# A two-layer diffusion trunk on eight cores: differential attention with P as the stationary operand, and the banks of the other attentions in turn

## The chip, the cores and the metric

One Trainium2 chip, all 8 cores; each core computes one sample of a batch of 8 and exchanges nothing with the others. The metric is the device time of the slowest core in microseconds, from launch to the end. Each core has TensorE (matmul and weight load), VectorE, ScalarE, GpSimd and SyncE, which here only issues DMAs.

## The reference

Two layers over 2048 latent tokens (a grid of 32 rows of 64) and 256 context tokens, width 1024. Each layer: RMS norm with a shift and scale from the conditioning vector, two kinds of attention side by side, an output projection with a gated residual, then a SwiGLU FFN (hidden 2816) with a gated residual.

```python
# layer 0: 8 heads of latent attention over all 2304 keys, 8 heads of neighbourhood attention (8 x 16 window + context)
# layer 1: 8 heads of windowed GQA (+-128 tokens + context, sink logit), 4 heads of differential attention over all keys
def diff_attend(q, k, v, lam, scale):
    s = jnp.einsum('bqhcd,bkhcd->bhcqk', q, k).astype(jnp.float32) * scale   # c = 2 maps a head, d = 64
    p = jax.nn.softmax(s, axis=-1)
    w = (p[:, :, 0] - lam * p[:, :, 1]).astype(v.dtype)
    return jnp.einsum('bhqk,bkhe->bqhe', w, v)                              # e = 128
o_d = rms_norm(o_d, p['diff_subln_g']) * (1 - lam_init)
o = jnp.concatenate([o_c, o_d], axis=-1) @ p['w_out']
```

## The kernel before

All activations are kept feature by token, in chunks of 512 tokens (0 to 3; chunk 4 is the 256 context tokens). One arena of SBUF is shared by phase. Eight phases run in order: `P0a` (norm 1 and the latent attention's projections), `A0a` (latent attention), `P0b` (neighbourhood projections), `A0b` (neighbourhood attention, output projection, norm 2), `F0` (FFN), `P1` (projections of layer 1), `A1` (GQA, then differential attention, output projection, norm), `F1` (FFN). Between phases that are not in `FLOW` every engine waits for the others (`begin`, `end`).

The order of the work is written out: `proj_items` lists the items of a projection phase, `attn_steps` the steps of an attention phase with side work beside a step and a list `late` of the group that ends at a step. Every engine walks the same list with a lag of its own, strictly in order. In an attention step k TensorE issues the scores of one key block for a pair of heads (or the two maps of one differential head) into one of two pairs of banks (0/1, 2/3; L783), then the side work of step k, then PV of step k-3. ScalarE takes the exp of both 512-column halves in one instruction (L962). The values' matmuls (L808) accumulate over the key blocks of a group in banks 4 and 5, always the same. In the first three attentions V carries a block of ones, so a bank holds the values and the denominators; after a group VectorE copies them out (`evacuate`, L1231 and L1232), takes a reciprocal (or ScalarE Ln and Exp) and multiplies. In the differential attention V has 128 columns, so two more matmuls with an all-ones matrix (L813) put the denominators into banks 6 and 7. The result is feature by token; its sum of squares over 128 features takes a matmul (step `sln`), and the output projection takes whole steps (`op`, L755) in the score banks. In the neighbourhood attention the output projection is side work (`opx`, L722) in banks 6 and 7, in halves of four matmuls; `nsx` sums the squares for norm 2. The modulation slabs of the conditioning (`ada`, L698) are side work as well, from a ring of three buffers that GpSimd's queue fills (L1476).

Names of lines in the rows: L625 to L650 projections; L668 to L684 sums of squares; L689 the rotation of rope; L863 gate and up, L874 down projection; L924 ScalarE's square; L947/L949 Ln and Exp of a norm; L1131, L1148, L1191 rope's cosine, sine and final product on VectorE, L1422 its sum on GpSimd; L1228 copies of the differential banks; L1293 the residual; L1305 norm 2 on VectorE and L1467 its shift on GpSimd; L1443 the shift of norm 1 on GpSimd; L1459 the rotary parts of q and k times their norm, 32 partitions each, on GpSimd. x of a chunk is loaded whole (L1565) once the norm of the chunk before has read it.

## Time and profile before

| | us |
|---|---|
| median of 3 runs (2953.7 to 3166.48) | 2955.34 |
| the profiled execution | 2953.94 |
| its span, first to last instruction of the slowest core | 2952.4 |
| busy: TensorE matmul / weight load | 2491.9 / 1030.2 |
| busy: ScalarE, VectorE, GpSimd | 1415.1, 969.5, 636.1 |

The longest of the three runs, 3166.48, is a disturbed one. The cores' spans lie between 2933.4 and 2952.4 us at mean granted clocks of 0.902 to 0.910. Matmuls are pipelined, so their mean duration in the profile (0.38 us at 512 columns) is longer than their distance (0.216).

### The profile page before, as it was taken

The page shows a single profiled execution, that of the slowest core. Times are in us where ns is not written, and L with a number is a line of the kernel's source. Part 1 is how long each engine was busy: PE and PEld are TensorE (multiplying, and loading weights), DVE is VectorE, ACT ScalarE, POOL GpSimd, SP SyncE. Part 2 cuts the span into 40 slices and gives each one's busy share as a digit, 9 for nine tenths or more (in the row PEclk, how much of TensorE's full clock was granted, in tenths as well). Part 3 has the DMA queues.
Part 4 walks back from the last instruction along what each step waited for, and adds up shares of the span by engine and source line. Part 5 has one row for each costly group of instructions (what it writes and reads, how often), then busy time and mean ns, then how long its engine had stood idle before and what let it go on. Part 6 is the DMA issues. An engine that isn't in the chain of part 4 may idle for free.

```text
span 2952.4 us, 39554 instructions; the slowest of 8 cores (2933.4 to 2952.4 us)
## 1 busy us (share of the span) xinstructions
PE 2491.9 (84%) x11986; PEld 1030.2 (35%) x11986; DVE 969.5 (33%) x1515; ACT 1415.1 (48%) x1966; POOL 636.1 (22%) x711
## 2 busy tenths in 40 slices
PE   2555789897877759999999996789898888999999
PEld 1111233333322224664444442222323233444444
DVE  1454232322365632221222564551222122211111
ACT  1464678786765511221221775668686774110100
POOL 4777221100111161110111444300011014100000
PEclk9666789899888879999999997659999999999999
DMA  8310563203322279211106202450010116811010
GB/s 144 100 51 16 71 100 44 43 15 127 72 70 79 79 157 172 72 54 55 43 29 153 69 23 44 60 106 1 29 43 36 44 65 118 160 65 61 15 54 29
DMA packets 146148, 204.23 MB, mean 69 GB/s; under 512 B 9632, under 2 KB 96032, under 8 KB 145952
## 3 DMA queue, kind: packets, MB, share of 16 engines
q0 software_dynamic: 58752, 73.82, 16.7%
q1 hardware_dynamic: 87200, 127.89, 13.1%
q8 instruction: 112, 1.84, 0.3%
q14 instruction: 84, 0.69, 0.1%
HBM read 221.46 MB, written 54.00 MB: 93 GB/s over the span
## 4 chain that ended last, share of the span: by engine, by line
PE 71%; DVE 8%; issue 7%; POOL 5%; ACT 5%; DMA 4%; DVEq 0%; another core or an unknown queue 0%; ACTq 0%; POOLq 0%; SPq 0%
PE ps L863 21%; PE ps L808 12%; PE ps L874 11%; PE ps L783 10%; PE ps L647 4%; PE ps L813 3%; PE ps L755 2%; DVE arena L1232 2%; POOL arena L1467 2%; PE ps L722 2%; PE ps L650 2%; DMA arena<-h_n 1%; DVE arena L1231 1%; DMA arena<-ada 1%; DMA arena<-xin 1%
## 5 line engine op out<-in xcount | busy, mean ns | idle before, releaser
L962 ACT ACTIVATE arena<-ps 128x1024 bf16<-128x1024 f32 (+5 forms) x856 | 763.4, 929 | 319.3 <-PE ps L783 313.4
L808 PE MATMUL ps<-arena 128*128 128x512 bf16 (+5 forms) x1712 | 542.3, 395 | 136.2 <-DVE arena L1232 108.3
L863 PE MATMUL ps<-arena 128*128 128x512 bf16 (+1 forms) x3168 | 649.3, 367 | 6.0 <-DVE arena L1389 2.8
L783 PE MATMUL ps<-arena 64*128 64x512 bf16 (+6 forms) x1712 | 416.6, 398 | 67.9 <-ACT arena L962 20.9
L863 PEld LDWEIGHTS ps<-arena 128*128 128x128 bf16 x3168 | 309.6, 98 | 343.6 <-issue 7.9
L1467 POOL TENSOR_SCALAR arena<-arena,mod 128x512 bf16<-128x512 f32 (+1 forms) x112 | 170.6, 1536 | 1117.4 <-DVE arena L1305 1117.4
L1090 ACT ACTIVATE arena<-ps 128x512 bf16<-128x512 f32 (+1 forms) x198 | 113.4, 573 | 618.4 <-PE ps L863 611.3
L874 PE MATMUL ps<-arena 128*128 128x512 bf16 (+1 forms) x1584 | 326.5, 369 | 5.4 <-DMA arena<-wd 5.4
L1389 DVE TENSOR_TENSOR arena<-ps,arena 128x512 bf16<-128x512 f32 (+1 forms) x198 | 130.8, 662 | 490.1 <-PE ps L863 461.9
L808 PEld LDWEIGHTS ps<-arena 128*128 128x128 bf16 x1712 | 136.8, 102 | 361.2 <-issue 297.5
L783 PEld LDWEIGHTS ps<-arena 64*128 64x128 bf16 (+1 forms) x1712 | 110.6, 98 | 392.7 <-issue 381.3
L1293 DVE SCALAR_TENSOR_TENSOR arena<-ps,mod,arena 128x512 f32<-128x512 f32 (+1 forms) x144 | 102.2, 719 | 415.9 <-PE ps L874 272.4
L874 PEld LDWEIGHTS ps<-arena 128*128 128x128 bf16 x1584 | 155.5, 98 | 175.2 <-issue 8.2
L647 PE MATMUL ps<-arena 128*128 128x512 bf16 (+1 forms) x776 | 172.7, 368 | 15.0 <-DMA arena<-h_n 13.3
L813 PE MATMUL ps<-arena,mats_s 128*128 128x512 bf16 x576 | 172.4, 381 | 0.0
L1476 POOL DMA_DIRECT2D arena<-ada x192 | 101.7, 606 | 311.4 <-PE ps L698 297.0
L1231 DVE COPY arena<-ps 64x512 f32<-64x512 f32 (+1 forms) x112 | 72.8, 650 | 268.8 <-PE ps L808 267.1
L924 ACT ACTIVATE arena<-ps 128x512 bf16<-128x512 f32 (+1 forms) x162 | 90.0, 556 | 125.1 <-PE ps L625 47.6
L1305 DVE SCALAR_TENSOR_TENSOR arena<-arena,modA 128x512 f32<-128x512 f32 (+1 forms) x112 | 98.1, 891 | 53.9 <-POOL arena L1467 28.4
L722 PE MATMUL ps<-arena 128*128 128x512 bf16 (+1 forms) x320 | 87.6, 410 | 29.2 <-DVE arena L1293 20.5
L1422 POOL TENSOR_TENSOR arena<-arena 128x512 f32<-128x512 f32 x64 | 87.3, 1365 | 109.0 <-DVE arena L1148 107.7
L647 PEld LDWEIGHTS ps<-arena 128*128 128x128 bf16 x776 | 74.5, 99 | 94.1 <-issue 23.0
(112 smaller groups left out, 2023.4 us busy)
## 6 DMA issues: line engine op xcount, KB each, us to landing
arena<-ada POOLq DMA_DIRECT2D x192, 128.0 KB, 5.5
arena<-xin SPq DMA_DIRECT2D x8, 2048.0 KB, 11.1
h_n<-arena SPq DMA_DIRECT2D x16, 1024.0 KB, 6.0
arena<-h_n SPq DMA_DIRECT2D x16, 1024.0 KB, 6.6
x_mid<-arena SPq DMA_DIRECT2D x32, 512.0 KB, 2.8
arena<-x_mid SPq DMA_DIRECT2D x8, 2048.0 KB, 10.5
arena<-wd POOLq DMA_DIRECT2D x44, 256.0 KB, 50.8
arena<-wg POOLq DMA_DIRECT2D x48, 192.0 KB, 18.8
```

Source lines behind the costliest of these rows:

```text
L647: ins = e.matmul(pb[b][:, 0:N], m['wi'][k][:, col:col + 128], m['h'][sl][:, k, 0:N], start=(k == 0), stop=(k == 7))
L722: ins = e.matmul(pb[b][:, 0:N], m['wo'][:, k, d * 128:(d + 1) * 128], rhs, start=(k == 0), stop=(k == 7))
L783: ins = e.matmul(pb[b + j][:, 0:hi - lo], lhs, rhs, start=True, stop=True)
L808: ins = e.matmul(pb[4 + j][:, lo:hi], lhs, P[:, j, 0:hi - lo], start=(i == 0), stop=last)
L813: ins = e.matmul(pb[6 + j][:, lo:hi], mt('one'), P[:, j, 0:hi - lo], start=(i == 0), stop=last)
L863: ins = e.matmul(pb[b][:, 0:N], m[w][gi][:, k, fo:fo + 128], h[:, k, 0:N], start=(k == 0), stop=(k == 7))
L874: ins = e.matmul(pb[b][:, 0:N], m['wd'][f][:, d * 128:(d + 1) * 128], m['act'][f][:, 0:N], start=(f == 0), stop=(f == NF - 1))
L962: e.activation(m['PT'][PTS[key]][:, :, 0:hi - lo], pair[SLOT[key]][:, :, 0:hi - lo], AF.Exp, scale=96 ** -0.5 if kind == 'mla' else 0.125) ...
L1090: e.activation(m['sg'][f % 2][:, 0:N], pb[b][:, 0:N], AF.Silu).then_inc(FREE_A[b].h, FREE_A[b].up((st, c, f)))
L1231: e.tensor_copy(m['val'][i][o, 0:N], pb[4 + j][o, 0:N])
L1389: e.tensor_tensor(m['act'][f][:, 0:N], pb[b][:, 0:N], m['sg'][f % 2][:, 0:N], ALU.mult).then_inc(FREE_D[b].h, FREE_D[b].up((st, c, f)))
L1467: e.tensor_scalar(h[:, b, 0:N], m['tmp'][b % 2][:, 0:N], Bc(b), None, ALU.add).then_inc(HB.h, HB.up((st, c, b)))
```

## The change

The diff rewrites more than one part. What it does, by phase:

- All attentions but the differential: `pv_bank` gives groups banks 4/5 and 6/7 in turn; side work goes to the pair that is not in use (`side_banks`), after the steps 5 and on; after the last group it has six banks.
- `P0a`: x is loaded in four parts, squared in four parts into the buffer of h, and the norm's eight blocks (`nb`) are spread among the items of the chunk before. The rotary parts of four heads are multiplied in one instruction of 128 partitions (`qp`, `kp`) after a sum of squares of their own, and placed by DMA. Values are copied by VectorE. The first modulation is loaded by rows, 1 MB a DMA, and summed in one bank.
- `P0b`, `P1`: the last chunk's value items stand at the end; `P0b`'s h for chunk 4 is loaded during `A0a`.
- `A0b`: x comes in four pieces, each as soon as its two blocks are normed and stored; the output projection of the chunk before stands in the first three groups, `nsx` in the fourth.
- `A1`: GQA's steps carry filler matmuls (`fil`), the slabs start at group 4; of the constants 768 columns are kept. Differential attention as below; its output projection is side work `opx` in bank 7. At the end the first halves of seven output blocks are summed in banks 0 to 6 before the last head is ready.
- `F0`: the down projection of the first chunk runs hidden block by hidden block into all eight banks, and waits for its weights in four groups.

```diff
+def pv_bank(st, g):
+    return 4 if g[0] == 'dif' or GI[st][g] % 2 == 0 else 6
...
-    dq, dk, dv = at(29.5, (4, S)), at(99, (4, T)), at(171.5, (18, 512))
+    dq, dk, dv = at(29.5, (4, S)), at(99, (4, T)), at(171.5, (18, 4, 129))
...
         def beside(st, x):
+            if x[0] == 'fil':
+                b = SB[st][x]
+                fill((b,), None)
+                del held[b]
+                e.matmul(pb[b], mt('one'), mats[:, 0:512], start=True, stop=True)
+                return
+            if x[0] == 'trn':
+                _, c, h = x
+                fill((7,), (st,) + x)
+                e.wait_ge(DIF.h, DIF[st, 'dif', c, h, 'b'])
+                for i in range(4):
+                    ins = e.matmul(pb[7][:, i * 128:(i + 1) * 128], AM[st]['onb'][:, i, :], mt('idn'), start=True, stop=True)
+                ins.then_inc(FULL[7].h, FULL[7].up((st,) + x))
+                return
...
+            B = pv_bank(st, s[1:4])
+            if kind == 'dif':
+                for r in range(8):
+                    b, o = 4 + r // 3, r % 3 * 129
+                    if i == 0 and r % 3 == 0:
+                        fill((b,), (st,) + s[1:4])
+                    ins = e.matmul(pb[b][:, o:o + 129], P[:, r % 2, r // 2 * 128:(r // 2 + 1) * 128], dv[:, mk, g, :],
+                                   start=(i == 0 and r % 3 == 0), stop=(last and r in (2, 5, 7)))
+                ins.then_inc(PVD.h, PVD.up(key))
+                return
             for j in range(2):
-                if kind == 'dif':
-                    lhs = dv[:, mk, g * 128:(g + 1) * 128]
...
-                ins = e.matmul(pb[4 + j][:, lo:hi], lhs, P[:, j, 0:hi - lo], start=(i == 0), stop=last)
-            if kind == 'dif':
-                if i == 0:
-                    fill((6, 7), ((st,) + s[1:4], 'den'))
-                for j in range(2):
-                    ins = e.matmul(pb[6 + j][:, lo:hi], mt('one'), P[:, j, 0:hi - lo], start=(i == 0), stop=last)
+                ins = e.matmul(pb[B + j][:, lo:hi], lhs, P[:, j, 0:hi - lo], start=(i == 0), stop=last)
...
         def group(st, g):
+            if kind == 'dif':
+                raw, few, on, sq = m['raw'], m['few'], m['on'], m['sqo']
...
+                e.reciprocal(few[:, 0:8], raw[:, :, 128]).then_inc(DIF.h, dif('r'))
...
+                e.tensor_scalar(few[:, 16:20], _view(few, 1, [[2, 4]]), lamt[:, 0:1], None, ALU.mult).then_inc(DIF.h, dif('l'))
+                e.tensor_tensor(on, _view(raw, 0, [[258, 4], [1, 128]]), _view(few, 0, [[2, 4], [0, 128]]), ALU.mult).then_inc(DIF.h, dif(0))
...
+                e.tensor_tensor(sq, _view(raw, 129, [[258, 4], [1, 128]]), _view(few, 16, [[1, 4], [0, 128]]), ALU.mult).then_inc(DIF.h, dif(1))
...
+                e.tensor_tensor(on, on, sq, ALU.add).then_inc(DIF.h, dif('o'))
...
+                e.tensor_tensor(sq, on, on, ALU.mult).then_inc(DIF.h, dif('s'))
...
+                e.tensor_reduce(few[:, 8:12], sq, AX.X, ALU.add).then_inc(SQO.h, SQO.up(key))
+                return
...
+            for i in range(4):
+                ins = stt(m['onb'][:, i, :], m['on'][:, i, :], m['few'][:, 12 + i:13 + i], m['sub'], ALU.mult, ALU.mult)
+            ins.then_inc(DIF.h, DIF.up((st,) + g + ('b',)))
...
+            elif kind in ('qp', 'kp'):
...
+                e.tensor_tensor(m['pk'][i][:, 0:N], rp[:, 0:N], R[:, 0:N], ALU.mult).then_inc(PF.h, PF.up(q))
...
+                    for n, h in enumerate((0, 2, 1, 3)):
+                        e.dma_start(out=(q0 if kind == 'qp' else k0)[64:96, 4 * j + h, t0:t0 + N], in_=m['pk'][i][32 * n:32 * n + 32, 0:N]
...
+                    for j in range(4):
+                        if p is not None:
+                            e.wait_ge(NX.h, NX[st, p, 2 * j + 1])
+                            e.wait_ge(XSP[j].h, XSP[j][st, p])
+                        e.dma_start(out=m['x'][:, 2 * j:2 * j + 2, 0:CH[c][1]], in_=chunk(src, c, 2 * j, 2 * j + 2)).then_inc(XP[j].h, XP[j].up((st, c)))
```

In the differential group VectorE's seven instructions follow one another, each behind a wait for the one it reads. ScalarE's Ln and Exp of the 4 sums stand eight steps after the group's last, the norm ten (`dif_norm`), the turning matmuls at step 12 of the next group (`trn`), and the copy of bank 7 into the mix right after.

## Rows read from the trace of the kernel before

**Rows 1.** Windows by stage: engines' busy time (x instructions), granted clock, DMA share, GB/s

```profile
0.00:293.00 293.00, 134.54 (x534) 47.62 (x535) 118.08 (x174) 129.69 (x220) 196.95 (x181) 0.73 0.34 78
293.00:680.00 387.00, 321.12 (x1632) 128.38 (x1630) 126.37 (x138) 281.24 (x296) 71.70 (x129) 0.85 0.37 55
...
791.00:1093.00 302.00, 208.86 (x958) 71.92 (x956) 169.57 (x316) 153.10 (x219) 79.79 (x97) 0.80 0.36 95
1627.00:1819.00 192.00, 165.69 (x856) 75.60 (x853) 112.39 (x169) 139.45 (x263) 83.85 (x60) 0.96 0.11 35
1819.00:1990.00 171.00, 128.68 (x683) 36.35 (x682) 84.03 (x207) 106.58 (x155) 42.35 (x80) 0.62 0.55 90
1990.00:2466.00 476.00, 429.15 (x1950) 142.66 (x1948) 103.69 (x141) 352.64 (x396) 39.24 (x25) 0.99 0.10 34
2466.00:2491.00 25.00, 16.23 (x65) 6.68 (x65) 8.71 (x13) 6.22 (x8) 21.56 (x42) 0.80 1.00 177
```

The columns behind the length are TensorE, its weight load, VectorE, ScalarE and GpSimd.

**Rows 2.** The page's groups of instructions, PV and a weight load

```profile
L808 PE MATMUL ps<-arena 128*128 128x512 bf16 (+5 forms) x1712 | 542.3, 395 | 136.2 <-DVE arena L1232 108.3
...
L783 PEld LDWEIGHTS ps<-arena 64*128 64x128 bf16 (+1 forms) x1712 | 110.6, 98 | 392.7 <-issue 381.3
```

**Rows 3.** ScalarE in time, latent attention, one group: start, length

```profile
522.96 1.02 ACT L962 ACTIVATE arena<-ps 128x1024 bf16<-128x1024 f32 x1 [2.98 <-PE ps L783]
524.66 16.35 ACT L962 ACTIVATE arena<-ps 128x1024 bf16<-128x1024 f32 x17 [0.68 <-PE ps L783]
544.02 1.02 ACT L962 ACTIVATE arena<-ps 128x1024 bf16<-128x1024 f32 x1 [3.00 <-PE ps L783]
```

**Rows 4.** ScalarE and TensorE in time, differential attention

```profile
2008.99 1.02 ACT L962 ACTIVATE arena<-ps 128x1024 bf16<-128x1024 f32 x1 [0.27 <-PE ps L783]
2010.28 1.02 ACT L962 ACTIVATE arena<-ps 128x1024 bf16<-128x1024 f32 x1 [0.27 <-PE ps L783]
...
2014.67 0.38 PE L808 MATMUL ps<-arena 128*128 128x512 bf16 x1 [0.62 <-DVE arena L1228]
```

**Rows 5.** TensorE in time, projections of layer 1, 128-column matmuls

```profile
1700.83 0.61 PE L650 MATMUL ps<-arena 128*128 128x128 bf16 x8
1701.27 1.89 PE L647 MATMUL ps<-arena 128*128 128x512 bf16 x8
```

**Rows 6.** The chain of waits around F0: start, length

```profile
1054.94 37.77 DMA arena<-h_n
...
1170.91 5.06 another core or an unknown queue
...
1279.92 17.27 PE ps L863 x80
```

**Rows 7.** All engines in time, end of P1 and start of A1

```profile
1810.71 0.69 DVE L1191 TENSOR_TENSOR arena<-arena 128x512 bf16<-128x512 f32 x1 [1.57 <-POOL arena L1422]
1818.82 1.03 PE L783 MATMUL ps<-arena 64*128 64x512 bf16 x4 [11.91 <-POOLq L488]
...
1830.10 0.35 PE L698 MATMUL ps<-cTb,arena 128*128 128x2 bf16 x8 [7.98 <-DMA arena<-ada]
```

**Rows 8.** Who waited for whom, 790 to 1093: us, times, longest

```profile
PE ps L808 <- DVE arena L1232: 38.9, 35, 4.9
DVE arena L1293 <- DMA arena<-xin: 32.8, 4, 21.2
```

**Rows 9.** Groups of instructions by form, 90 to 289

```profile
L1459 POOL TENSOR_TENSOR arena<-arena 32x512 bf16<-32x512 f32 x64 | 80.6, 1259 | 21.0 <-ACT arena L949 12.7 <-POOL arena L1422 0.6
...
L1443 POOL TENSOR_SCALAR arena<-arena,mod 128x512 bf16<-128x512 f32 x24 | 39.5, 1664 | 0.7 <-POOL arena L1422 0.7
...
L949 ACT ACTIVATE arena<-arena 128x512 f32<-128x512 f32 x43 | 27.1, 630 | 3.9
L947 ACT ACTIVATE arena<-ps 128x512 f32<-128x512 f32 x43 | 25.4, 591 | 6.4 <-PE ps L668 3.2 <-PE ps L682 2.4 <-PE ps L678 0.6
```

**Rows 10.** Window in F1, columns as in rows 1

```profile
2566.00:2576.00 10.00, 10.00 (x48) 4.57 (x47) 1.98 (x3) 0.60 (x1) 0.00 (x0) 1.00 0.09 32
```

701 lines of the change are left out of this document (421 added, 280 removed).

## Prediction

> **What bounds the kernel now.** I read the per-stage windows first [rows 1]. No engine is full outside the two FFN stages; each attention or projection stage is held by hand-offs. The costliest hand-off is in the page [rows 2]: the PV matmul (L808) stands 108 us behind the last copy out of its two banks (L1232). The stream of ScalarE in the latent attention shows how it looks [rows 3]: 17 exps run at a pitch of (16.35 - 1.02)/16 = 0.958 us, then the engine is idle 3.0 and 0.68 us. From exp 522.96 to 544.02 a head pair takes 21.06 us for 18 key blocks, where 18 x 0.958 = 17.24 would do. The differential attention is different: one exp each 1.29 us with a gap of 0.27 us before it [rows 4], so TensorE's six 512-column matmuls are the bound, and the wait for the banks there is 0.62 us.
>
> **Prices.** A 512-column matmul at the 2.4 GHz level: 80 in 17.27 us [rows 6], 0.2159 us. Eight 128-column matmuls, each with its own weight load, start at 1700.83 and the next group at 1701.27 [rows 5]: 0.44 us, 0.055 each.
>
> **Part 1, latent attention (293 to 680).** PV alternates between banks 4/5 and 6/7, so the next pair fills while VectorE copies. Nothing is added to the copy. 16 pairs x (17.24 + 0.06) = 277 us. The four 2-block context groups come between the first pairs; with two sets the third group can still meet a copy: 4 x (1.1 + 1.0) = 8. First group until the clock is at 2.4 GHz: 4. Head 1, tail as before 8.4 (last PV, four copies at 0.69, a reciprocal of 3.4, the product). Sum 299 against 387: **88 saved**, in which are the 10 us of waiting for the first modulation slab (ada now starts at the second pair) and the 5.5 us load of h, now issued before the stage ends. The ada blocks cost as before; a block stays inside the 0.958. Bounds: 75 to 100.
>
> **Part 2, differential attention (1990 to 2466).** Per key block the two 512-column PV and two all-ones matmuls (4 x 0.2159 = 0.86) become eight of 129 columns (0.44). With scores, 0.43 + 0.44 = 0.87, the same load as the latent attention's four, so ScalarE's loop of 0.958 becomes the bound. Chunk 0: 72 x 0.958 = 69 plus 4 x 1.2 for the single set of banks 4 to 6 (three copies of about 0.5 us, of which the first is waited for) = 74. Chunks 1 to 3 also carry the output projection of the chunk before, in halves of four matmuls beside a step: each makes a step of 1.73 us against 0.96, and with two score slots ScalarE loses 0.8 each time: 18 x 0.8 = 14. So 3 x (74 + 14) = 264. Sum 338 against 476: **138 saved**. VectorE gets three copies, reciprocal, two small scalings, four 512-wide operations, a reduction, four 128-wide norms and the copy of the turned tile: about 6.6 us per pair at 0.69 us per 512 columns, beside 17; its chain from last PV to the sum of squares is 1.7 + 0.3 + 4 x 0.69 + 0.6 = 5.4 us, and ScalarE asks for it seven blocks into the next pair (6.3 us): covered. TensorE waits for the norm at block 12 (11.5 us): covered by 4 us. Four turning matmuls cost 0.22 per pair, inside the 0.8 steps. If that cover were gone: 1 us per pair, 16. Nearest row for the operation that the trace does not have, 129 columns onto P as weights, is the 128-column row [rows 5]; from the other side stands a matmul paced by its whole load, 98 ns in the page's mean [rows 2] against 55. I take 55: it is a stream of load and matmul pairs too.
> The trace has 55 ns per matmul at 128 columns [rows 5] and 216 ns at 512 [rows 6]. The Trainium skill ("TensorE: Matmul & The Clock Gate", Back-to-back issue gap) speaks against this part: in a real stream of load and matmul pairs it gives about 81 ns at 128 columns and 131 at 512. By these the eight short matmuls (0.65 us) would cost more than the four long ones (0.52). The measurement decides; at 81 ns beside the measured 216 a block would be 1.08 us, and the stage some 37 us longer than my sum.
>
> **Part 3, windowed GQA (1819 to 1990).** Alternating banks, ada slabs from group 4 on, and a filler matmul (512 columns, result unused) in most steps. The first 8 us go: TensorE waited for the slab at 1830.10 with the score slots full [rows 7]. Then 160 us for 16 groups, 10 each, at a granted clock of 0.62, mostly the 1.2 GHz level [rows 1]. At 2.4 GHz TensorE needs 4 x 2432 columns = 4.1 us a group plus 1.0 for fillers, ScalarE 6 us (107 busy / 16 = 6.7 [rows 1]), VectorE 5.3. Full clock all the time would give 7.2; at 1.2 GHz all the time fillers would make it 10.2. I take 8: 128 us, plus 2 for the head: **41 saved** of 171, bounds 5 to 58.
>
> **Part 4, neighbourhood attention (791 to 1093).** Copies waited for: 38.9 us; x load waited for: 32.8 [rows 8]. The load comes in pieces as soon as two blocks are normed, and the first residual stands later. The banks go as in part 1. What is late next is VectorE: 169.6 busy [rows 1], unchanged, some 10.7 us per pair of the long chunks, held in bursts by GpSimd (8 norm blocks at 1.54). I price context 9, chunks 40, 51, 51, 45: 196, where 12, 47, 72, 70 and 56 passed. Tail from the last PV to F0's first matmul: h took 37.8 us [rows 6], since the weights of F0 (54 blocks of 0.5 MB in f32) went in at the same time; h is still issued behind PV, but x is in front of it no longer, and six banks instead of two take the last output projection: 45 becomes about 36. Sum 232 of 302: **70 saved**, bounds 45 to 90.
>
> **Part 5, first projection (0 to 293).** GpSimd is the bound: 64 products of 32 partitions at 1.26 us (80.6) and 24 shifts at 1.66 in 199 us [rows 9]. The change packs four heads into one product of 128 partitions (16 per chunk become 4, saving 15 us of the 48 per chunk), places them by DMA (16 issues per chunk on SP's queue, some 8 us, behind them only loads that are two chunks early), loads x in parts, squares in parts, interleaves the norm. It adds four sums of three matmuls a chunk, with a Ln and an Exp each: ScalarE per chunk 4.2 + 8.3 + 2 + 15 x 1.22 = 33 us (square sums at 0.59, Ln 0.59, Exp 0.63 [rows 9]); v copies go to VectorE (28 us a chunk). TensorE has 94 matmuls a chunk, 20 us at one level and 40 at the other; the clock was 0.73 here. Pitch 39 for 48.5: 3 x 9.5 = 28; chunk 0's early load: 10; tail 58 to 45: 13: **50 saved**, bounds 25 to 70. The modulation by row blocks (8 DMAs of 1 MB for 32) moves the same bytes and I cost it at nothing; GpSimd's 17 us of issues lie under the transfer, and were they all shown, they would be worth 5.
>
> **Part 6, the rest.** P1 ends with the values: the chain of the last rope (to 1811.4) and the 7.4 us from there to the first score [rows 7] come to lie beside 8 us of matmuls: **11**, bounds 0 to 14. P0b likewise **3**. F0's first down projection goes by hidden block into eight banks and starts on the first weights: the wait of 5.06 [rows 6]: **5**. A1's tail holds seven half sums ready in banks 0 to 6: 8 us earlier, but the DMA engines are full until about 2567 [rows 10] with F1's weights and its down projection began at 2569, so 6 come back as a wait: **2**. The ones column of V, the 768 kept columns of constants, the piecewise wd semaphores: nothing, off the path; should ScalarE's copies into the 129-wide rows go at half rate, 10 us.
>
> **Sum:** 88 + 138 + 41 + 70 + 50 + 11 + 3 + 5 + 2 = 408. The span of 2952.4 becomes 2544; the profiled run took 2953.9, that is 1.5 more, and the median shown is 2955.3, 1.4 above that. Forecast 2546.
>
> **Rivals.**
> (A) My forecast, its own range 2490 to 2605. Chance 0.62.
> (B) P as weights is paced by the load: 98 ns instead of 55, a block 0.43 + 0.78 = 1.21, the stage 288 x 1.21 + 48 + 16 = 412, that is 74 more: 2620. For: every weight load in the page is 98 ns [rows 2], and P is new each time. Against: [rows 5] has eight fresh loads in 0.44. Chance 0.11.
> The 81 ns of the skill's section named above lie between, and would give 2583.
> (C) The clock stays down: fillers do not lift GQA (30 of the 41 lost), and the one set of banks lets it fall after each differential pair (2 us each, 32), as it did in the latent attention, where after the copies a step took 1.7 us; and 15 in the neighbourhood stage: 2623. For: 0.62 in GQA. Against: 0.99 in the differential stage with waits for the same banks [rows 1, 4]. Chance 0.12.
> (D) The stages reach the busiest engine: projection pitch 33, neighbourhood 25 less, GQA 7.2: 2546 - 18 - 10 - 25 - 13 = 2480. Against: strict order on four engines has cost 20% all over this trace. Chance 0.13.
> (E) Slower than before. Eight short matmuls a block, with loads that hide nothing, hold TensorE at 1.2 GHz in the differential stage: 2 x 0.43 + 8 x (0.107 + 0.098) = 2.5 us a block, 722 + 64 = 786 for the stage, 310 more than today, while the other parts give 270: 2992. It decides from 2.37 us a block, where (476 + 270 - 64)/288 stands. Against it both rows of prices. Chance 0.02.
> That alternating banks don't do what they are for could be so where a copy itself comes late: VectorE is held by the reciprocal and by norms. It would show as waits for the same line, and its price is in C.
>
> **How the numbers follow.** The range reaches to B, C and D: 2470 to 2635; outside are E and their edges, about 0.14. A measurement of this kernel tells about 2% from no change, 59 us. Faster by more: A to D less a hundredth for two of them together, 0.97; within 2%: that hundredth; slower: E, 0.02.
>
> **What would show it.** PV in A0a without a wait for L1232's copy, pairs at 17.3; the differential stage at about 338 with ScalarE the busiest and exps at 0.96; eight 129-column matmuls in 0.44; GQA's clock above 0.8; H of P0a's chunks 39 apart; F0 beginning near 882. I would be wrong through many small shares: parts 3 to 5 are prices for order, not for work.

## The result, and the profile after

The changed kernel takes 2727.2 us, the kernel before 2953.7: a ratio of 0.923 (95% interval 0.921 to 0.925). The forecast was 2546 with a range of 2470 to 2635, so the direction was right, the time lies outside the range, and 227 us were saved where 408 were forecast. The profile shows the slowest core, core 4, with a span of 2725.7. All times are those of runs in which both dies of the chip ran alike, as medians where there are several (kernels 5 and 12 of the experiments have one each).

Names of lines in the rows of the changed kernel: L851 scores; L1064 their exp; L885 PV, and L874 PV of the differential attention; L1318 and L1319 the copies out of the PV banks, L1313 those of the differential attention; L1078 and L1080 ScalarE's Ln and Exp of the denominators; L1405 the masks; L774 a modulation block; L692 projections; L1564 the shift of norm 1; L1547 the sum of rope; L940 gate and up, L966 down projection; L1411 the residual; L1695, L1699 and L1711 the load of x, the load of h and the store of h. In the kernels of the experiments the numbers are shifted by a few lines.

By stage, in the order of the columns of [rows 1]:

```profile
0.00:282.20 282.20, 148.61 (x585) 52.28 (x595) 125.89 (x188) 142.36 (x257) 115.18 (x98) 0.78 0.38 90
282.20:607.00 324.80, 290.75 (x1602) 117.58 (x1634) 126.70 (x138) 278.15 (x296) 68.31 (x129) 0.95 0.45 64
...
714.80:990.50 275.70, 189.69 (x942) 71.54 (x960) 167.10 (x316) 151.66 (x220) 89.28 (x108) 0.86 0.41 104
...
1520.80:1709.20 188.40, 164.52 (x845) 75.58 (x861) 113.06 (x170) 140.81 (x263) 86.95 (x61) 1.00 0.12 36
1709.20:1876.50 167.30, 125.31 (x716) 39.65 (x729) 80.18 (x205) 104.56 (x153) 42.33 (x80) 0.75 0.57 92
1876.50:2217.20 340.70, 309.69 (x3123) 186.48 (x3148) 144.27 (x275) 290.14 (x336) 34.45 (x21) 0.99 0.11 39
2217.20:2262.20 45.00, 16.13 (x68) 6.74 (x70) 14.96 (x26) 4.64 (x6) 37.43 (x66) 0.75 0.90 178
```

| stage | before | after | saved | forecast |
|---|---|---|---|---|
| first projection (P0a) | 293 | 282 | 11 | 50 |
| latent attention (A0a) | 387 | 325 | 62 | 88 |
| P0b | 111 | 108 | 3 | 3 |
| neighbourhood, to F0's first matmul (A0b) | 302 | 276 | 27 | 70 |
| F0 | 534 | 530 | 4 | 5 |
| P1 | 192 | 188 | 3 | 11 |
| windowed GQA | 171 | 167 | 4 | 41 |
| differential | 476 | 341 | 135 | 138 |
| last PV to F1's first matmul, and F1 | 25 + 461 | 45 + 463 | -22 | 2 |

The sum is 227. The largest line of the table came out, and two of the smallest (P0b, F0); nearly all of the miss lies in the parts that only reorder work. The waits that took the place of the old ones can be read off.

**Latent attention.** ScalarE in time, beside [rows 3]:

```profile
365.52 1.02 ACT L1064 ACTIVATE arena<-ps 128x1024 bf16<-128x1024 f32 x1 [4.46 <-PE ps L851]
...
391.91 1.02 ACT L1064 ACTIVATE arena<-ps 128x1024 bf16<-128x1024 f32 x1 [5.34 <-PE ps L851]
393.57 33.53 ACT L1064 ACTIVATE arena<-ps 128x1024 bf16<-128x1024 f32 x35 [0.64 <-PE ps L851]
428.14 34.38 ACT L1064 ACTIVATE arena<-ps 128x1024 bf16<-128x1024 f32 x36 [1.04 <-PE ps L851]
```

VectorE and TensorE just before the first of these rows:

```profile
358.17 3.35 DVE L1358 RECIPROCAL arena<-arena 128x512 f32<-128x512 f32 x1
...
363.34 0.35 PE L774 MATMUL ps<-cTb,arena 128*128 128x2 bf16 x8 [3.44 <-DVE arena L1319]
```

Where no small context group is near, 36 exps stand in a row at (34.38 - 1.02)/35 = 0.953 us, as forecast (17.7 us a pair with the gap of 1.04 in every second one, 17.24 forecast). Behind each context group ScalarE is idle 4.5 to 5.3 us. The row of L774 names the wait: not PV, but the first block of the modulation (L774), which stands ahead of PV in TensorE's order and borrows the bank pair that is just being copied out (L1319), behind a reciprocal of 3.4 us on VectorE (L1358). The two rows after such gaps stand 391.91 - 365.52 = 26.4 us apart; over the four pairs it is 25.5 in the mean.

**Windowed GQA.** All engines in time, one group's end:

```profile
1839.86 0.68 DVE L1319 COPY arena<-ps 64x512 f32<-64x512 f32 x1
...
1840.64 0.72 ACT L1078 ACTIVATE arena<-arena,es_sink 128x512 f32<-128x512 f32 x1 [2.10 <-DVE arena L1319]
...
1841.99 1.98 ACT L1064 ACTIVATE arena<-ps 128x768 bf16<-128x768 f32 x3
...
1842.92 0.28 PE L851 MATMUL ps<-arena 64*128 64x256 bf16 x2 [1.64 <-ACT arena L1064]
```

and who waited for whom in the stage (us, times, longest):

```profile
DVE arena L1405 <- ACT arena L1064: 31.8, 25, 1.8
ACT arena L1078 <- DVE arena L1319: 27.8, 15, 2.1
PE ps L851 <- ACT arena L1064: 26.8, 21, 1.6
...
PE ps L783 <- DVE arena L1319: 5.3, 8, 0.9
```

PV no longer waits for the copies. But ScalarE takes the Ln of the denominators (L1078) four steps behind the last block, waits 2.1 us for the last copy, and the exps of the next group queue behind it; the masks and the scores wait for those. Before, this wait lay beside PV's wait for the same copies; ScalarE's part of it in the kernel before, in the same stage:

```profile
ACT arena L975 <- DVE arena L1232: 26.0, 16, 2.0
```

The last row of the list of waits is new: the filler matmuls (L783) borrow banks that are still being copied out, and wait for it in front of PV. The granted clock of the stage is 0.75, where more than 0.8 was forecast. On the eight cores of this run the stage takes 161 to 168 us. In the neighbourhood attention L1078 waits 39.8 us in 17 cases.

**Differential attention.** TensorE in time, beside [rows 4, 5]:

```profile
1951.13 0.63 PE L874 MATMUL ps<-arena 128*128 128x129 bf16 x8
1951.69 0.39 PE L851 MATMUL ps<-arena 64*128 64x512 bf16 x2
1952.01 0.63 PE L874 MATMUL ps<-arena 128*128 128x129 bf16 x8
```

and ScalarE:

```profile
1955.39 7.45 ACT L1064 ACTIVATE arena<-ps 128x1024 bf16<-128x1024 f32 x8
```

A block takes TensorE 1952.01 - 1951.13 = 0.88 us (0.87 forecast), the exps come each (7.45 - 1.02)/7 = 0.92 (0.958 forecast), back to back, so ScalarE is the bound. Only the sum of the block is firm: from the first short matmul to the scores pass 0.56 us, and from the scores to the next short ones 0.32, where 0.44 and 0.43 were forecast. The first chunk takes some 73 us for 74, the three others some 89 for 88. The weight load in the page of the profile still has a mean of 98 ns; eight of these are 0.78 us, more than the 0.56 in which eight pairs pass, so the loads' own length does not pace this stream:

```profile
L874 PE MATMUL ps<-arena 128*128 128x129 bf16 x2304 | 185.2, 222 | 10.7 <-DVE arena L1313 6.4
L874 PEld LDWEIGHTS ps<-arena 128*128 128x128 bf16 x2304 | 137.5, 98 | 77.3 <-issue 62.5
```

**Start of F1.** SyncE's queue after the last PV (2217.2), and the wait of TensorE:

```profile
2222.51 0.48 SPq L1695 DMA_DIRECT2D arena<-x_l  x1
2223.13 2.91 SPq L1699 DMA_DIRECT2D arena<-h_n  x1
```

```profile
PE ps L940 <- DMA arena<-h_n: 23.1, 1, 23.1
```

The norm of the third chunk now ends 5 us after the last PV, SyncE loads x behind it and h behind x, GpSimd issues the weights from 2221.9 on, right behind the same norm, and h lands 38.6 us after its issue. In front of F0 h was issued at 960.5, 15 us after the last PV, and landed 29.7 us later.

**First projection and the barrier.** The first matmuls of the first and of the last chunk of 512 tokens:

```profile
91.39 3.57 PE L692 MATMUL ps<-arena 128*128 128x512 bf16 x8 [9.12 <-POOL arena L1564]
...
233.44 3.28 PE L692 MATMUL ps<-arena 128*128 128x512 bf16 x8 [5.72 <-POOL arena L1564]
```

and the same of the kernel before:

```profile
89.83 3.57 PE L625 MATMUL ps<-arena 128*128 128x512 bf16 x8 [5.84 <-POOL arena L1443]
...
231.26 3.57 PE L625 MATMUL ps<-arena 128*128 128x512 bf16 x8 [3.71 <-POOL arena L1443]
```

The chunks are (233.44 - 91.39) / 3 = 47.4 us apart, with GpSimd busy 115 us in place of 197 [rows 1]. Before, by the same count, they were (231.26 - 89.83) / 3 = 47.1 us apart. So the pitch did not fall at all, the first chunk comes 1.6 us later in place of 10 earlier, and the 11 us saved all lie behind the last of these matmuls (293 - 231.3 = 61.7 became 48.8; 13 forecast). At the end of P1, beside [rows 7], GpSimd's last sum and TensorE's first score are:

```profile
1699.33 1.67 POOL L1547 TENSOR_TENSOR arena<-arena 128x512 f32<-128x512 f32 x1 [0.26 <-DVE arena L1222]
...
1709.21 1.04 PE L851 MATMUL ps<-arena 64*128 64x512 bf16 x4 [4.36 <-POOLq L556]
```

8.2 us as before, though the values' matmuls now run beside them until 1704.8.

### The profile page after: what moved, and what is told of

It is laid out like the page before. It is cut to its first block, busy times and chain, and to the rows that moved or that the text cites. A ratio compares the mean times of both kernels' runs of the same rounds, so it can differ in the third digit from the quotient of the medians.

```text
span 2725.7 us, 42560 instructions; the slowest of 8 cores (2707.2 to 2725.7 us)
## 1 busy us (share of the span) xinstructions
PE 2327.8 (85%) x13080; PEld 1069.9 (39%) x13294; DVE 1017.0 (37%) x1674; ACT 1355.8 (50%) x1939; POOL 561.8 (21%) x629
## 4 chain that ended last, share of the span: by engine, by line
PE 70%; issue 8%; ACT 6%; DVE 6%; POOL 5%; DMA 4%; POOLq 0%; ACTq 0%; DVEq 0%; SPq 0%; another core or an unknown queue 0%
PE ps L940 23%; PE ps L966 10%; PE ps L851 9%; PE ps L885 7%; PE ps L874 4%; PE ps L815 3%; PE ps L715 3%; ACT arena L1064 3%; DMA arena<-h_n 3%; POOL arena L1587 2%; DVE arena L1319 2%; POOL arena L1564 2%; PE ps L718 2%; PE ps L692 2%; DVE arena L1318 1%
## 5 line engine op out<-in xcount | busy, mean ns | idle before, releaser
L1064 ACT ACTIVATE arena<-ps 128x1024 bf16<-128x1024 f32 (+5 forms) x856 | 745.6, 934 | 172.7 <-PE ps L851 168.1
L940 PE MATMUL ps<-arena 128*128 128x512 bf16 (+1 forms) x3112 | 650.5, 369 | 51.1 <-DMA arena<-h_n 42.9
L851 PE MATMUL ps<-arena 64*128 64x512 bf16 (+6 forms) x1712 | 393.8, 379 | 84.6 <-ACT arena L1064 69.5
L940 PEld LDWEIGHTS ps<-arena 128*128 128x128 bf16 x3168 | 310.5, 98 | 389.1 <-issue 55.8
L885 PE MATMUL ps<-arena 128*128 128x512 bf16 (+3 forms) x1088 | 317.5, 374 | 22.4 <-DVE arena L1403 6.6
L966 PE MATMUL ps<-arena 128*128 128x512 bf16 (+1 forms) x1383 | 285.1, 365 | 1.3
L1411 DVE SCALAR_TENSOR_TENSOR arena<-ps,mod,arena 128x512 f32<-128x512 f32 (+1 forms) x144 | 102.4, 720 | 374.7 <-PE ps L966 231.9
L851 PEld LDWEIGHTS ps<-arena 64*128 64x128 bf16 (+1 forms) x1712 | 106.9, 95 | 315.6 <-issue 276.8
L966 PEld LDWEIGHTS ps<-arena 128*128 128x128 bf16 x1408 | 137.7, 98 | 147.4
L874 PE MATMUL ps<-arena 128*128 128x129 bf16 x2304 | 185.2, 222 | 10.7 <-DVE arena L1313 6.4
L874 PEld LDWEIGHTS ps<-arena 128*128 128x128 bf16 x2304 | 137.5, 98 | 77.3 <-issue 62.5
L885 PEld LDWEIGHTS ps<-arena 128*128 128x128 bf16 x1136 | 99.0, 101 | 127.3 <-issue 57.2
L1596 POOL DMA_DIRECT2D arena<-ada x160 | 84.8, 592 | 265.8 <-PE ps L774 251.3
L1318 DVE COPY arena<-ps 64x512 f32<-64x512 f32 (+1 forms) x112 | 72.8, 650 | 130.2 <-PE ps L885 127.9
L1547 POOL TENSOR_TENSOR arena<-arena 128x512 f32<-128x512 f32 x64 | 89.9, 1405 | 128.7 <-DVE arena L1222 127.5
L1049 ACT ACTIVATE arena<-ps 128x512 f32<-128x512 f32 (+1 forms) x172 | 95.7, 557 | 39.3 <-PE ps L736 30.2
```

Source lines behind the costliest of these rows:

```text
L851: ins = e.matmul(pb[b + j][:, 0:hi - lo], lhs, rhs, start=True, stop=True)
L874: ins = e.matmul(pb[b][:, o:o + 129], P[:, r % 2, r // 2 * 128:(r // 2 + 1) * 128], dv[:, mk, g, :], start=(i == 0 and r % 3 == 0), stop=( ...
L885: ins = e.matmul(pb[B + j][:, lo:hi], lhs, P[:, j, 0:hi - lo], start=(i == 0), stop=last)
L940: ins = e.matmul(pb[b][:, 0:N], m[w][gi][:, k, fo:fo + 128], h[:, k, 0:N], start=(k == 0), stop=(k == 7))
L966: ins = e.matmul(pb[b][:, 0:N], m['wd'][f][:, d * 128:(d + 1) * 128], m['act'][f][:, 0:N], start=(f == 0), stop=(f == NF - 1))
L1064: e.activation(m['PT'][PTS[key]][:, :, 0:hi - lo], pair[SLOT[key]][:, :, 0:hi - lo], AF.Exp, scale=96 ** -0.5 if kind == 'mla' else 0.125) ...
```

## The experiments

Each edit is made to the changed kernel (2727). Fourteen kernels were run, numbered 1 to 6 and 8 to 15; where an expectation says "the first call", it means kernels 1 to 4. The columns are the stages of the table above (us, of the slowest core of one run of each), the last from the last PV to F1's first matmul. A row of the table is one core. The cores of one and the same run differ by up to 8 us in P0a, A0b, GQA and "to F1", in a few cases by up to 13 (GQA in kernels 9 to 11, A0b in 6, "to F1" in 5), and by less in the other stages.

| kernel | us | P0a | A0a | A0b | F0 | P1 | GQA | dif | to F1 |
|---|---|---|---|---|---|---|---|---|---|
| changed | 2727.2 | 282 | 325 | 276 | 530 | 188 | 167 | 341 | 45 |
| 1 blocks later | 2701.9 | 282 | **296** | 278 | 530 | 188 | 167 | 342 | 47 |
| 2 Ln later | 2662.3 | 281 | 324 | **254** | 530 | 188 | **126** | 341 | 46 |
| 3 h first | 2712.1 | 281 | 325 | **256** | **536** | 188 | 164 | 343 | **44** |
| 4 two a step | 2714.9 | **270** | 324 | 277 | 531 | 188 | 165 | 341 | 48 |
| 5 one pair, no fillers, twice | 2859.5 | 280 | **367** | 278 | 530 | 188 | **157** | **447** | 41 |
| 6 one pair, Ln later | 2758.6 | 280 | 325 | **304** | 531 | 190 | **169** | 341 | 45 |
| 8 h first, norm earlier | 2721.1 | 282 | 325 | 256 | 535 | 190 | 166 | **360** | **25** |
| 9 Ln later, no fillers | 2657.7 | 280 | 325 | 252 | 530 | 189 | **125** | 341 | 43 |
| 10 all, weights wait | 2576.7 | 268 | 295 | 235 | 529 | 186 | 131 | 339 | 22 |
| 11 all, norm earlier | 2596.9 | 270 | 295 | 235 | 530 | 186 | 130 | 351 | 28 |
| 12 no drain | 2719.6 | 281 | 325 | 274 | 531 | **186** | 164 | 342 | 44 |
| 13 as 10, with fillers | 2578.9 | 270 | 295 | 235 | 529 | 187 | 129 | 341 | 22 |
| 14 product four times | 2751.1 | **307** | 323 | 276 | 530 | 188 | 167 | 342 | 45 |
| 15 four a step | 2719.3 | **275** | 325 | 276 | 530 | 189 | 166 | 342 | 44 |

### Latent attention: which order

```diff
-where = {5 + 4 * j: [('ada',) + slabs[0] + (j,)] for j in range(4)}
+where = {9 + 2 * j: [('ada',) + slabs[0] + (j,)] for j in range(4)}
```

> The changed kernel, with the four modulation blocks of a latent-attention pair at steps 9, 11, 13, 15 in place of 5, 9, 13, 17. Nothing is left out. Theory 1 (a block borrows the pair of banks that the head pair before has just left, and at step 5 it stands in TensorE's order in front of the copies that empty it): in the changed kernel 9 such waits sum to 19.7 us, up to 4.3 behind the 2-block context groups, and ScalarE then stands idle 4.5 to 5.3 us. They go: the four head pairs with a context group fall from 25.4 to about 20.5 us, the other long pairs from 17.7 to about 17.3 on average, and the stage (284 to 607, 323 us) becomes 298 to 302; the kernel 2727 becomes about 2704. Rival (the wait only passes to the next PV, because VectorE's reciprocal of 3.4 us ahead of the context group's copies is what is late): pairs with a context group stay at 24 or more, the stage at 318 or more, the kernel at 2722 or more.

The stage fell from 325 to 295.7, the kernel to 2701.9. ScalarE in time:

```profile
347.78 14.71 ACT L1064 ACTIVATE arena<-ps 128x1024 bf16<-128x1024 f32 x16 [0.51 <-PE ps L851]
...
373.57 47.44 ACT L1064 ACTIVATE arena<-ps 128x1024 bf16<-128x1024 f32 x50 [0.85 <-PE ps L851]
```

Theory 1 holds, and the rival falls: the gaps of 4.5 to 5.3 are gone, and 50 exps pass without one. The stage is then 3 us below the 299 of the forecast.

### Attention with denominators: ScalarE's Ln

```diff
-for g in late.get(k - 4, []):     # ScalarE: Ln, Exp
+for g in late.get(k - 6, []):
-for g in late.get(k - 5, []):     # VectorE: product
+for g in late.get(k - 7, []):
```

(for the chunks of 512 tokens; the context chunk stays.)

> The changed kernel, with ScalarE's Ln and Exp of a group's denominators two steps later in its order (six steps behind the last block in place of four) and VectorE's product with them two later (seven for five), in the windowed GQA and the neighbourhood attention, for chunks of 512 tokens. Nothing is left out. Theory 1 (ScalarE takes the Ln up to 2 us before VectorE's four copies are done, and holds the next exps for it: 27.8 us of such waits in the GQA stage and 39.8 in the neighbourhood stage): GQA (1709 to 1873, 164 us) becomes 138 to 150, the neighbourhood stage up to its last PV 8 to 20 us shorter, the kernel about 2695. Rival (ScalarE has room, and TensorE's and VectorE's in-order work bound both stages, GQA above all at the 1.2 GHz level): both stages within 4 us of 164 and 276, the kernel 2720 or more.

GQA went from 167 to 125.5, the neighbourhood stage from 276 to 254. The window of GQA:

```profile
1685.00:1810.50 125.50, 108.54 (x729) 37.40 (x730) 80.15 (x205) 103.53 (x153) 42.33 (x80) 0.87 0.76 119
```

and ScalarE's Ln, now without a wait, in two groups in turn:

```profile
1744.05 0.72 ACT L1078 ACTIVATE arena<-arena,es_sink 128x512 f32<-128x512 f32 x1
...
1751.53 0.72 ACT L1078 ACTIVATE arena<-arena,es_sink 128x512 f32<-128x512 f32 x1
```

A group takes 7.5 us. The gain is larger than the 27.8 us of the wait, and the granted clock rose with it from 0.75 to 0.87; what part of the rest is the clock's isn't shown. The time is past the low end that I gave (138), on theory 1's side. The eight cores take 121 to 125.5.

> Ln and Exp of the denominators two steps later as in the second kernel of the first call, but with one pair of banks (4 and 5) for PV in the windowed GQA and the neighbourhood attention. Nothing is left out. What the alternation is worth once ScalarE does not hold the exps: theory 1 (both waits were in the way, each of the two changes frees one): the next group's PV waits for the copies again, 1.5 to 2 us per group, 16 groups: GQA 150 to 160 in place of 125.5, the neighbourhood stage 10 to 25 us longer than 254; the kernel 2700 to 2720. Rival (ScalarE's Ln was the only thing in the way, and the alternation gives nothing): GQA within 4 of 125, the kernel within 10 of 2662.

The edit on top of the last is `pv_bank` returning 4 for these two attentions. GQA takes 169 (150 to 160 expected) and the neighbourhood stage 304 (264 to 279), as in the kernel before (171 and 302), and the kernel 2758.6 (2700 to 2720): the cause is theory 1's, its price was far too low. PV waits for the copies again:

```profile
PE ps L885 <- DVE arena L1322: 31.8, 30, 1.4
```

So the two waits lay side by side behind the same copies. With alternating banks alone GQA takes 167, with the late Ln alone 169, with both 125.5: each is worth 42 or 43 us once the other is there. What each is worth by itself is less clean, since the kernel before (171) also has no fillers, and stands 8 us for a modulation slab at its start; against it, alternation gave 4 us with the fillers and 14 without (157, kernel 5 below), the late Ln 2 with them. Neither wait can be priced by its own row.

> The second kernel of the first call (Ln and Exp of the denominators two steps later) without the filler matmuls of the windowed GQA; they fill nothing but time. Theory 1 (the clock of that stage, 0.87 with the Ln later, rose because TensorE no longer stands behind ScalarE, and the fillers are worth little): GQA stays within 5 us of 125.5 and the clock above 0.8. Rival (the fillers lift the clock): the clock falls back towards 0.6 to 0.75 and the stage to 140 or more.

The edit is `where = {}` for the fillers. GQA takes 125.0 at a clock of 0.79: theory 1 in the time; the clock lies just under its 0.8 and above the rival's 0.75. That is the slowest core. The eight cores of this one run take 119.6 to 131.2 us, at clocks from 0.89 down to 0.72, the longest at the lowest clock; with the fillers it was 121 to 125.5 at 0.93 to 0.87. The medians are 125.6 without and 122.9 with them. So the fillers hold the clock up, and are worth 3 us at most here, which one run of each can't tell from nothing.

### One kernel, three stages

> The changed kernel with three edits in three stages, each read between its own boundaries. (a) Latent attention with one pair of banks (4 and 5) for all its PV: if alternation is what the stage gained, 325 goes back to 360 to 375; rival, the new order of the modulation blocks gained it: below 335. (b) Windowed GQA without its filler matmuls, whose results nothing uses: if they hold the clock up (0.75 here, 0.62 before), the 167 becomes 171 to 178; rival, they only lengthen TensorE's queue: 160 to 167. (c) Each of the eight 129-column matmuls of a differential block is issued twice, so numerator and denominator are both doubled and the quotient stays. If a load and matmul pair costs 0.055 us, a block is 0.43 + 0.88 = 1.31, TensorE becomes the bound, and the stage is 288 x 1.31 + 48 x 0.86 + some 10 = 425 to 450 for 341; if it is paced by the load (98 ns) or by 81 ns, a block is 1.7 to 2.0 and the stage 540 or more, and then the eight of the changed kernel would already have cost 0.65 or more a block.

(a) The latent attention takes 367 with one pair of banks, 325 with two, so in the changed kernel alternation is worth 42 of the 62 us, and the rest of the new order 20. (b) GQA takes 157 without fillers, 10 less than with them, at a clock of 0.68 in place of 0.75: the rival, and more than it gave. On all eight cores it is 157 to 159 against 161 to 168. Here TensorE's order is what everything waits for, and a filler is one more instruction in it, which waited 5.3 us for the copies besides (L783 in the list of waits above). (c) The differential stage takes 446.5:

```profile
1907.50:2354.00 446.50, 433.18 (x5427) 314.88 (x5454) 147.85 (x278) 308.97 (x336) 39.16 (x24) 1.00 0.09 30
```

and in time, with sixteen short matmuls a block:

```profile
2000.15 1.09 PE L875 MATMUL ps<-arena 128*128 128x129 bf16 x16
2001.17 0.39 PE L851 MATMUL ps<-arena 64*128 64x512 bf16 x2
2001.50 1.09 PE L875 MATMUL ps<-arena 128*128 128x129 bf16 x16
```

A block is 1.35 us; the eight more cost 1.35 - 0.88 = 0.47, 0.059 each, and all sixteen with their loads 1.02, 0.064 each. With 55 ns forecast and 98 for rival B, the price is settled. The Trainium skill's 81 ns at 128 columns ("TensorE: Matmul & The Clock Gate", Back-to-back issue gap) lie above what either count gives here.

### The start of the FFNs

```diff
 for k, c in enumerate(o):
+    if c == o[-1]:        # wait for the last PV, load h
+        first_h()
     ... wait for the norm of the chunk before; load x
```

> The changed kernel, with one move in the queue of SyncE: the load of h for the first chunk of each FFN is issued as soon as the last PV has run, ahead of the loads of x for the last chunk, which wait for the norm of the chunk before. Nothing is left out. Theory 1 (h is issued at 960.5 and 2223.1, 15 and 6 us after the last PV, and so together with 2 MB of x and the FFN's weights, and lands 29.7 and 38.6 us later): h is issued within 1 us of the last PV and lands within 10; the first FFN begins when the last output projection ends, near 971 to 976 in place of 990.5, and the second near 2230 to 2240 less that shift, in place of 2262; but the weights of the second FFN are still DMA-bound, so of its 25 us some 10 may come back as a wait in front of the down projection. The kernel: 2727 less 15 to 20 less 12 to 25, so 2682 to 2700. Rival (the queues share the DMA engines whatever the order, so h stays 30 us wherever it is issued): the first FFN begins near 976 to 980, the second near 2250, the kernel 2708 or more.

F0 began 20 us earlier (255.8): h was issued at 944.2, at the last PV, and landed 6.5 us later. Of the 20, 5 came back inside F0 as waits of its first chunk. F1 gained 1.4 only, and the kernel, 2712.1, lies where the rival put it. SyncE's queue and TensorE's wait (the last PV ends at 2200.2):

```profile
2204.96 0.36 SPq L1711 DMA_DIRECT2D h_n<-arena  x1
2205.47 0.48 SPq L1699 DMA_DIRECT2D arena<-h_n  x1
2206.09 2.90 SPq L1695 DMA_DIRECT2D arena<-x_l  x1
...
2243.85 6.49 PE L940 MATMUL ps<-arena 128*128 128x512 bf16 x17 [22.18 <-DVE arena L1411]
```

and the two loads with KB and us from issue to landing:

```profile
arena<-h_n SPq DMA_DIRECT2D x1, 1024.0 KB, 21.9
arena<-x_l SPq DMA_DIRECT2D x1, 2048.0 KB, 36.5
```

h was no longer the last; x was. The residual (L1411) needs it to empty the banks that F1's first matmul wants. My theory had named one load of two. For F1 the edit also did less than it was meant to: h was issued 5.3 us after the last PV and not within 1, since the store of the third chunk's h stands in front of both loads in SyncE's queue and waits for that chunk's norm. The two loads only changed places, 0.6 us apart.

> The changed kernel with h loaded first as in the third kernel of the first call, and in the differential attention the output projection of the chunk before pulled together (steps 15 to 46 of 72 in place of 15 to 52) with the sum of squares at steps 51 and 52 in place of 59 and 60, so that the norm is done some 8 us before the last PV in place of 5 us after it. Nothing is left out. Theory 1 (with h first, the second FFN began 43.6 us after the last PV because the residual waited 22 us for x, 2 MB that were issued together with the weights): x is issued about 8 us before the last PV and the weights, lands in 12 us, and the first matmul of the FFN comes 22 to 28 us after the last PV; part of it returns as a wait for wd in front of the down projection, so the kernel is 2712 less 8 to 20. Rival (x is slow of itself, 2 MB in 36 us): the tail stays at 36 or more.

The tail fell to 24.5, inside theory 1's 22 to 28, but not as it says: x was not issued 8 us before the last PV. The load of h now stands in front of it and waits for the last PV (2221.5):

```profile
2221.61 0.36 SPq L1699 DMA_DIRECT2D arena<-h_n  x1
2222.11 0.47 SPq L1695 DMA_DIRECT2D arena<-x_l  x1
```

x was issued 0.6 us after it, in place of 5.9. What changed is the order against the weights' first load of GpSimd: h came 0.4 us ahead of it and x 0.1 us behind, in place of 0.6 and 1.3 behind, and they landed in 7.0 and 22.7 us in place of 21.9 and 36.5. The stage in front grew by 17 to 19 us, and F1 by 10, so the kernel was 9 slower than with h first alone. ScalarE shows the stall of the stage, once per chunk, and TensorE's waits in F1 the other part:

```profile
2108.49 1.02 ACT L1064 ACTIVATE arena<-ps 128x1024 bf16<-128x1024 f32 x1 [4.54 <-PE ps L851]
```

```profile
PE ps L966 <- DMA arena<-wd: 7.7, 1, 7.7
```

GpSimd paces the eight pieces of the norm, VectorE stands behind it, and the copies out of the one set of banks come late (TensorE waited 4.0 us for L1313 just before that row). That cost I had left out.

### The first projection, and the barrier

```diff
-r += [it] + others[i:i + 1]
+r += [it] + others[2 * i:2 * i + 2]
```

> The changed kernel, with the stream norm of the first projection stage woven in two of its pieces per item in place of one (eight products of the next chunk beside four items, and the squares of the one after beside two). Nothing is left out. Theory 1 (the chunks' pitch of 48 us is a chain through strict orders: projection of the front 10 us, squares spaced over four items 11 us, their sum, then eight products spaced over nine items 20 us, each behind the rope and the squares of its item; no engine is more than 55% busy): the pitch of the chunks' first projections becomes 40 to 44, the stage 284 becomes 262 to 272, the kernel about 2710. Rival (the items' own work, which the pieces now hold up, takes the 48 us: the pieces come earlier and the items later): the pitch stays at 46 to 50 and the kernel at 2722 to 2735.

Stage 270.4; the first and the last of four front groups:

```profile
90.64 3.57 PE L692 MATMUL ps<-arena 128*128 128x512 bf16 x8 [6.70 <-POOL arena L1564]
...
222.02 3.57 PE L692 MATMUL ps<-arena 128*128 128x512 bf16 x8 [2.90 <-POOL arena L1564]
```

The pitch is 131.4 / 3 = 43.8, against 47.4 in the changed kernel and 47.1 before it. Theory 1.

> The changed kernel with the norm's pieces of the first projection stage woven four per item, where the changed kernel has one and an earlier run two (pitch of the chunks 47.4 and 43.8 us, stage 282 and 270). Nothing is left out. Theory 1 (the spacing of the pieces still is on the path: TensorE waits 2.9 us a chunk for the last shift): pitch 41 to 43, stage 262 to 268. Rival (GpSimd's eight shifts of 1.57 us in a row, 12.6 us, are now the length of that part and hold the rope products behind them): pitch 43.5 to 46, stage 269 to 277.

Stage 274.6: the rival. Eight shifts in a row hold the rope products behind them (the first shifts of two chunks stand 45.6 us apart).

> The changed kernel, where each packed product of GpSimd in the first projection stage (1.26 us, four a chunk) is issued four times, with the same operands and the same result, so that GpSimd works about as long as it did with 16 products a chunk. Nothing is left out. The step of the prediction (GpSimd is the bound, and packing takes 15 us off each chunk): the stage of 281 to 282 grows by about what was forecast to be saved, 35 to 60 us, to 317 or more. Rival (GpSimd has room, 117 of 284 us; the pace is the chain through four strict orders, in which a product of 1.26 us becomes one of 5.0 and some of it falls on the chain): 284 to 300.

Stage 307.2, 25 more, for 71 us more work of GpSimd (busy 186 us in place of 115). Both theories miss: GpSimd is no bound, but some 35% of what is added to it lands on the chain. By that reckoning packing gave about 25 us, and the rest of the stage's change (sums of three matmuls, a Ln and an Exp for each, VectorE's copies, norm pieces in turn) took 14 of them back; that split is argued, not shown, and no kernel with the old 16 products a chunk in the new order was run.

```diff
-e.drain().then_inc(END['pool'].h, ...)
+alone()                                   # wait for its last operation
+e.nop().then_inc(END['pool'].h, ...)
```

> The changed kernel, where GpSimd at the end of the second projection stage signals when its last instruction has completed, in place of a drain. Nothing is left out. Both before and after the change the first scores of the windowed GQA come 8.2 us after the last rope sum of GpSimd (1810.6 to 1818.8, and 1701.0 to 1709.2), though 8 us of matmuls now lie there. Theory 1 (the 8.2 us are GpSimd's drain itself): the first scores come 1 to 3 us after the last rope sum or with the last values' copies (1705), so the stage of 188.5 becomes 183 to 185 and the kernel 3 to 5 us less. Rival (the barrier waits for something else of that length, so the matmuls at the end gave what they could): 188 to 189 and no change.

P1 takes 185.6, and the first score comes 5.3 us after the last sum, 1.5 after the last matmul. Three of the 8.2 us were GpSimd's drain, and now ScalarE is the last. That is theory 1 with a little less than it gave (183 to 185). All eight cores have 185 to 186 in place of 188 to 189; the kernel's time of 2719.6 is that of one run, and more of it than these 3 us can't be put down to the edit.

### All together

> All mends together: modulation blocks at steps 9 to 15, Ln of the denominators two steps later, no fillers in the windowed GQA, h loaded first, norm pieces two per item in the first projection, no GpSimd drain at the end of the second projection, and for the second FFN: the weights of GpSimd's queue wait until x of the last chunk has landed, and the first chunk's down projection goes by hidden block into eight banks, as in the first FFN. Nothing is left out. If the gains add: 2727 - 29 (latent) - 42 (GQA) - 22 - 20 (neighbourhood) + 5 (first FFN, waiting for its norm) - 12 (first projection) - 4 (drain) - 15 (second FFN's start) = 2588, range 2575 to 2605. Rival for the last term (holding the weights back costs in front of the down projection what it gives at the start): 2600 to 2615.

2576.7, ratio to the kernel before 0.871 (0.870 to 0.873), 150 us faster than the changed kernel, 11 us below the 2588 to which the expectation had added the single gains. In GpSimd's queue the weights wait for x, which lands 13.9 us after its issue (2096.2) in place of 36.5; h lands in 9.2:

```profile
2110.61 4.29 POOL L1597 DMA_DIRECT2D arena<-wu  x8 [15.63 <-DMA arena<-x_l]
```

F1 begins 21.9 us after the last PV, and nothing comes back: F1 is 462 us, in place of 463.5. The down projection by hidden block, which was meant to see to that, was not run apart from the waiting weights.

> As the kernel with all mends, but the weights don't wait for x; in their place the norm of the third chunk of the differential attention alone is asked for at steps 49 and 50 of the last chunk, so that x of the last chunk is loaded before its last PV. Nothing is left out. In the kernel where the norm was moved in every chunk the stage grew by 17 us, 5.6 a chunk: GpSimd paces the eight pieces at 1.6 us through two buffers, VectorE waits for it and the copies out of the single set of banks come 4.5 us late. Theory 1: here that is paid once, the stage is 341 to 347, the first matmul of the second FFN comes 24 to 30 us after the last PV, and with the down projection by hidden block little of it returns: 2575 to 2600, within 10 us of the kernel with all mends. Rival (the stall falls in the last group and is not hidden, and the weights are as late): over 2600.

2596.9: in theory 1's range of times, but 20 us behind kernel 10 and not within 10. The stall in the last group cost 11 us, not 5, and the tail was 28. What the edit was for did not happen here either: h (2103.6) waits in front of x (2104.2) for the last PV (2103.5), and x took 26.5 us. x loaded ahead of the last PV was not tried.

> The kernel with all mends (weights of the second FFN behind x), but with the filler matmuls of the windowed GQA left in. They were worth nothing beside the Ln two steps later alone (125.5 with them at a clock of 0.87, 125.0 without at 0.79), yet in the kernel with all mends the stage took 131.0 at 0.73. Theory 1 (near a granted clock of 0.75 the stage is short of TensorE, and the fillers hold it up): clock 0.82 or more, the stage 123 to 127, the kernel 2571 to 2576. Rival (the 6 us are from elsewhere, such as the earlier start of the stage against the modulation slabs, and the fillers are in the way as they were before the Ln moved, when they cost 10 us): the stage 130 to 137, the kernel 2578 to 2586.

2578.9 and GQA 128.9, at a clock of 0.79 to 0.88 in its parts: between the two, no difference that can be told. Nor is there a loss of 6 us against the Ln later alone to explain. Core by core, kernel 10 takes 122 to 125 on seven cores (clocks 0.81 to 0.86) and 131 on the slowest (0.73); with the fillers seven cores take 121 to 125, and one 129. The same spread, 120 to 131, was there in kernel 9. In kernels 10 and 13 the slowest core is the one whose clock was lowest in this stage.

## Why the prediction was wrong

By its own steps:

- **Part 2, differential attention: right**, mechanism and size (341 for 338; block 0.88 for 0.87; ScalarE the bound), shown by its trace and by the doubled matmuls. Inside it two small errors met: ScalarE's loop was 0.92 for 0.958, and the steps with the output projection cost a little more than 0.8.
- **Part 1, latent attention:** the pairs of 17.24 are there, but for a gap of 1.04 in every second one. The step that failed is "the third group can still meet a copy: 4 x (1.1 + 1.0)": such a pair takes 25.5 us, 8 above 17.24 and not 2.1. It isn't the third group's PV but the first modulation block, whose place in TensorE's order I did not follow against the bank that it borrows. Moved by four steps, the stage is 296 for 299.
- **Part 3, GQA:** "At 2.4 GHz TensorE needs ..., ScalarE 6 us, VectorE 5.3 ... I take 8" added up engines and looked for no wait but the one removed (and put ScalarE at 6 beside its own 6.7). The trace before had ScalarE's wait for the same copies; it was hidden beside PV's (26.0 us there, 16 times, up to 2.0). With it gone too, the stage is 125 to 131 on the slowest cores, for 130. The fillers did not shorten the stage, as rival C said. The low clock was mostly a consequence: it rose from 0.75 to 0.87 when the wait went, with the same fillers. How far it is also a cause isn't shown; in kernel 9 the cores do the same work in 120 us at 0.89 and in 131 at 0.72.
- **Part 4, neighbourhood:** two steps failed. The same Ln (22 of the 43 short). And "h is still issued behind PV, but x is in front of it no longer": the pieces of x are in front, each behind a piece of the norm, and h was issued 15 us late (20). With both mended it is 235, for 232. That this meets the forecast is in part luck: the context and the four chunks took 6, 44, 57, 62 and 61 us (from first score to first score, the last to its last PV) for the forecast 9, 40, 51, 51 and 45, and in kernel 10 still 6, 38, 53, 56 and 54, 11 us over; the tail, 46 for 36, is 29 there. The two errors nearly cancel.
- **Part 5, first projection:** "GpSimd is the bound" is wrong: work added to GpSimd counts for 35%, and taking 82 us of work from it left the pitch at 47 us. "Pitch 39 for 48.5: 3 x 9.5 = 28" gave nothing (the 48.5 also leaves out the first, shorter of the three distances), "chunk 0's early load: 10" gave minus 1.6, "tail 58 to 45: 13" its 13. Weaving two pieces an item shows that the spacing of the norm's pieces was on the path (43.8); that the rest is a chain through the engines' strict orders is argued. The pitch of 39 was not reached by any weave; 25 us of the forecast 50 remain missing at 268, and that part stays open.
- **Part 6:** P1's "come to lie beside 8 us of matmuls" overlooked that 3 us were a drain, and that ropes still end the stage. A1's tail took the load of h as it was before; that the norm ends later, and x and h with it, was not looked up in SyncE's order: 20 us the other way.
- **The sum:** "I would be wrong through many small shares" was so, but nearly all in one direction: parts took a wait away and named the busiest engine as the next bound, where the next was another instruction; in the first three attentions it stood behind the same copies. Rival C had the nearest number (2623) and, but for the fillers, the wrong reason.

## What to carry to other kernels

When a wait is taken away, list everything that waits for the same event, in each engine's own order, before taking the busiest engine as the next bound: side by side, two waits of 2 us each cost 2 and hide each other, and only the removal of both shows (GQA: 167 and 169 with one removed, 125.5 with both). Work that borrows a freed buffer belongs as many steps behind as the copies take: four steps too early cost 29 us in the latent attention. A load that starts the next stage should be ahead, in its queue, of everything that waits for something later, and the bulk behind it should wait for it. And look up, after such a move, when each load of the queue was really issued: here h stayed behind a store, and then held x back, and both times the time of the kernel alone did not say so. Before a difference of a few us in a stage is explained, compare it with the spread of the cores of one run.
